# One layer of a hybrid decoder: attention scores, bias and maximum in one VectorE operation per head

### What is the reference?

```python
def swa_group(q, k, v, sinks, rel_bias):
    ...
    s = jnp.einsum("bnqhgd,bnkhd->bnhgqk", qb, kk).astype(jnp.float32) * (1.0 / math.sqrt(Dh))
    ...
    bias = jnp.transpose(bias.reshape(L, 2 * L, HK, G), (2, 3, 0, 1))
    prev_ok = (jnp.arange(nb)[:, None] > 0) | (jnp.arange(2 * L)[None, :] >= L)
    mask = in_window[None] & prev_ok[:, None, :]
    s = jnp.where(mask[None, :, None, None], s + bias[None, None], -jnp.inf)
    sink = sinks.astype(jnp.float32).reshape(HK, G)[None, None, :, :, None, None]
    m = jnp.maximum(jnp.max(s, axis=-1, keepdims=True), sink)
    p = jnp.exp(s - m)
    p = p / (jnp.sum(p, axis=-1, keepdims=True) + jnp.exp(sink - m))
    o = jnp.einsum("bnhgqk,bnkhd->bnqhgd", p.astype(vv.dtype), vv)
    return o.reshape(bsz, seq, D_ATTN)

def reference(...):
    ...
    u = rmsnorm(h, norm_mix_g[layer])
    proj = u @ w_in[layer]
    ...
    y_attn = rmsnorm(swa_group(q, k, v, attn_sinks[layer], rel_bias), attn_norm_g[layer])
    h = h + jnp.concatenate([y_ssd, y_attn], axis=-1) @ w_out[layer]
    h = h + moe_ffn(rmsnorm(h, norm_ffn_g[layer]), w_router[layer], b_router[layer],
                    w1[layer], b1[layer], w2[layer], b2[layer])
    return rmsnorm(h, norm_final_g)
```

### What does the change do?

The evacuation of q multiplies by `HD ** -0.5` as well. One `tensor_tensor_reduce` per head reads the score bank and the bias, writes the negated sum of both, and reduces it by minimum, starting from the negated sink, into the column of `nmax`. The exponential reads the negated scores with scale -1. The sink's exponential reads the sink with `nmax` as bias, one operation per head where one stood for the pair. The score banks are released by `nmax_made`, and the semaphore counts follow. The negated sinks are made once, ahead of the turns.

```diff
--- before.py
+++ after.py
@@ -216,9 +216,8 @@
         off += (4 * cols + 31) // 32 * 32
         return t
 
-    smax = small("smax", 32)
     nmax = small("nmax", 32)
-    sinkd = small("sinkd", 32)
+    neg_sinks = small("neg_sinks", 8)
     psums = small("psums", 32)
     esink = small("esink", 32)
     rden = small("rden", 32)
@@ -336,8 +335,8 @@
         tok_ps, tok_made, xs_made, bc_ps, decay_made, m_made, y_ps, y_read, state_made = map(
             sem, ("tok_ps", "tok_made", "xs_made", "bc_ps", "decay_made", "m_made", "y_ps",
                   "y_read", "state_made"))
-        sc_ps, sc_read, nmax_made, exp_made, pt_ps, pt_made, o_ps, o_read = map(
-            sem, ("sc_ps", "sc_read", "nmax_made", "exp_made", "pt_ps", "pt_made", "o_ps", "o_read"))
+        sc_ps, nmax_made, exp_made, pt_ps, pt_made, o_ps, o_read = map(
+            sem, ("sc_ps", "nmax_made", "exp_made", "pt_ps", "pt_made", "o_ps", "o_read"))
         ssq_made, mean_made, rms_made, normed = map(
             sem, ("ssq_made", "mean_made", "rms_made", "normed"))
         ms_made, rms_root = map(sem, ("ms_made", "rms_root"))
@@ -1336,14 +1335,17 @@
 
             def exps(a):
                 lo = P if a // 4 == 0 else 0
-                act.wait_ge(nmax_made, a + 1)
+                act.wait_ge(nmax_made, 2 * a + 2)
                 if a >= 2:
                     act.wait_ge(pt_ps, a - 1)
                 for i in range(2):
-                    A_(probs[a % 2][:, i, lo:], scores[a % 2][:, i, lo:], ACT.Exp,
+                    A_(probs[a % 2][:, i, lo:], scores[a % 2][:, i, lo:], ACT.Exp, scale=-1.0,
                        bias=nmax[:, 2 * a + i:2 * a + i + 1],
                        accum_out=psums[:, 2 * a + i:2 * a + i + 1]).then_inc(exp_made, 1)
-                A_(esink[:, 2 * a:2 * a + 2], sinkd[:, 2 * a:2 * a + 2], ACT.Exp).then_inc(exp_made, 1)
+                for i in range(2):
+                    col = slice(2 * a + i, 2 * a + i + 1)
+                    A_(esink[:, col], v["sinks"][:, 4 * i + a % 4:4 * i + a % 4 + 1], ACT.Exp,
+                       bias=nmax[:, col]).then_inc(exp_made, 1)
 
             def scan(c, q):
                 if q == 0:
@@ -1475,7 +1477,10 @@
                     dve.wait_ge(chunk_used, c + 1)
                     dve.wait_ge(dt_t_ps, 1)
                     for i in range(2):
-                        evac(q_t[:, 2 * (c - N_XBC - N_Z - 1) + i, :], bank[b + i][:, :])
+                        V.scalar_tensor_tensor(q_t[:, 2 * (c - N_XBC - N_Z - 1) + i, :],
+                                               bank[b + i][:, :], HD ** -0.5, rstd_row[:, :],
+                                               ALU.mult, ALU.mult).then_inc(proj_evac, 1)
+                        evacs[0] += 1
 
             for n in range(N_X):
                 for j in range(4):
@@ -1559,21 +1564,19 @@
                 lo = P if n == 0 else 0
                 s3 = psum[:, 4:6, 0:2 * P]
                 if a >= 2:
-                    dve.wait_ge(exp_made, 3 * (a - 1))
+                    dve.wait_ge(exp_made, 4 * (a - 1))
                 dve.wait_ge(sc_ps, a + 1)
-                V.scalar_tensor_tensor(scores[a % 2][:, :, lo:], s3[:, :, lo:], HD ** -0.5,
-                                       bias[:, j::4, lo:], ALU.mult, ALU.add).then_inc(sc_read, 1)
-                dve.wait_ge(sc_read, a + 1)
-                sl = slice(2 * a, 2 * a + 2)
-                step(V.tensor_reduce(smax[:, sl], scores[a % 2][:, :, lo:], AX.X, ALU.max))
-                step(V.tensor_tensor(smax[:, sl], smax[:, sl], v["sinks"][:, j::4], ALU.max))
-                step(V.tensor_tensor(sinkd[:, sl], v["sinks"][:, j::4], smax[:, sl], ALU.subtract))
-                V.tensor_scalar(nmax[:, sl], smax[:, sl], -1.0, None, ALU.mult).then_inc(nmax_made, 1)
+                for i in range(2):
+                    V.tensor_tensor_reduce(
+                        out=scores[a % 2][:, i, lo:], in0=bank[4 + i][:, lo:2 * P],
+                        in1=bias[:, 4 * i + j, lo:], scale=-1.0,
+                        scalar=neg_sinks[:, 4 * i + j:4 * i + j + 1], op0=ALU.add, op1=ALU.min,
+                        accum_out=nmax[:, 2 * a + i:2 * a + i + 1]).then_inc(nmax_made, 1)
 
             def softmax_out(a):
                 n, j = a // 4, a % 4
                 sl = slice(2 * a, 2 * a + 2)
-                dve.wait_ge(exp_made, 3 * a + 3)
+                dve.wait_ge(exp_made, 4 * a + 4)
                 step(V.tensor_tensor(rden[:, sl], psums[:, sl], esink[:, sl], ALU.add))
                 step(V.reciprocal(rden[:, sl], rden[:, sl]))
                 dve.wait_ge(o_ps, a + 1)
@@ -1620,6 +1623,7 @@
                 V.tensor_scalar(rms[:, 2 * c:2 * c + 2], ssq[:, 2 * c:2 * c + 2], 1.0 / 512, EPS,
                                 ALU.mult, ALU.add).then_inc(mean_made, 1)
 
+            step(V.tensor_scalar(neg_sinks[:, :], v["sinks"], -1.0, None, ALU.mult))
             dve.wait_ge(bias_loaded, 16)
             dve.wait_ge(cum_exp, 3)
             softmax_in(0)
@@ -1755,7 +1759,7 @@
                 n, j = a // 4, a % 4
                 lo = P if n == 0 else 0
                 if a:
-                    pe.wait_ge(sc_read, a)
+                    pe.wait_ge(nmax_made, 2 * a)
                 for i in range(2):
                     ps = slice(HD * i, HD * i + HD)
                     ins = MM(bank[4 + i][:, lo:256], q_t[ps, j, P * n:P * n + P],
@@ -1765,7 +1769,7 @@
             def attn_turn(a):
                 n = a // 4
                 blocks = (1,) if n == 0 else (0, 1)
-                pe.wait_ge(exp_made, 3 * a + 2)
+                pe.wait_ge(exp_made, 4 * a + 2)
                 if a:
                     pe.wait_ge(pt_made, a)
                 for i in range(2):
@@ -1861,7 +1865,7 @@
                     pe.wait_ge(tok_made, 2 * TT)
                     pe.wait_ge(m_made, 2 * TT)
                 elif k == 4:
-                    pe.wait_ge(sc_read, 16)
+                    pe.wait_ge(nmax_made, 32)
                 elif k == 6:
                     pe.wait_ge(pt_made, 16)
                 elif k == 2:
```

### Where does the old version spend its time?

The page is one execution under the profiler, slowest core; times in us unless marked ns, Lnnn a source line. Parts: engine busy times, 40 slices in busy tenths (PEclk is TensorE's granted clock), DMA queues, the critical chain, the costliest instruction groups (busy, mean ns, idle before and its releaser), DMA issues.

```text
span 1500.3 us, 21216 instructions
## 1 busy us (share of the span) xinstructions
PE 1437.8 (96%) x7130; PEld 1198.5 (80%) x7130; DVE 1244.2 (83%) x1257; ACT 985.3 (66%) x905; POOL 156.2 (10%) x96
## 2 busy tenths in 40 slices
PE   6998879899999999999999999999999999999996
PEld 4696769778888888888888888888888888888884
DVE  5553863779999999999999889999999999999986
ACT  5122662457777777777777777777777777777773
POOL 0000210001111111111111111111111111111101
PEclk9998989889999999999999999999999999999998
DMA  7732004579999999999999999999999999999954
GB/s 274 206 137 100 1 3 139 197 288 356 376 377 374 373 373 374 371 375 373 372 368 372 374 373 371 374 378 377 366 370 376 369 378 370 371 372 375 370 215 142
DMA packets 74096, 468.80 MB, mean 312 GB/s; under 512 B 9157, under 2 KB 11622, under 8 KB 22854
## 3 DMA queue, kind: packets, MB, share of 16 engines
q1 hardware_dynamic: 64982, 435.24, 76.1%
q0 software_dynamic: 9072, 33.03, 8.3%
HBM read 443.60 MB, written 24.64 MB: 312 GB/s over the span
## 4 chain that ended last, share of the span: by engine, by line
PE 88%; DVE 5%; DMA 3%; ACT 2%; issue 1%; POOL 0%; DVEq 0%; SPq 0%; ACTq 0%; POOLq 0%
PE psum L993 24%; PE psum L994 23%; PE psum L999 23%; DMA band_dram<-band_rows 2%; PE psum L1008 2%; PE psum L1672 2%; PE psum L1030 2%; PE psum L1673 2%; PE psum L1674 2%; PE psum L1038 2%; PE psum L1019 2%; PE psum L1693 1%; PE psum L1694 1%; PE psum L1695 1%; DMA xe<-u_dram,slot_token 0%
## 5 line engine op out<-in xcount | busy, mean ns | idle before, releaser
L565 DVE TENSOR_TENSOR w_lo<-ring,w_hi 128x2048 fp32r<-128x2048 f32 x384 | 876.0, 2288 | 103.0 <-ACT w_hi L556 102.6
L556 ACT ACTIVATE w_hi<-ring 128x2048 fp32r<-128x2048 f32 x384 | 735.5, 1916 | 158.4 <-PE psum L999 143.8
L993 PE MATMUL psum<-w_hi,xe_hi 128*128 128x512 f32 x1024 | 410.3, 401 | 0.9 <-issue 0.9
L994 PE MATMUL psum<-w_hi,xe_lo 128*128 128x512 f32 x1024 | 401.9, 392 | 0.0
L999 PE MATMUL psum<-w_lo,xe_hi 128*128 128x512 f32 x1024 | 276.2, 392 | 0.2 <-DVE w_lo L565 0.2
L999 PEld LDWEIGHTS psum<-w_lo,xe_hi 128*128 128x128 f32 x1024 | 192.7, 188 | 42.7 <-DVE w_lo L565 0.6
L993 PEld LDWEIGHTS psum<-w_hi,xe_hi 128*128 128x128 f32 x1024 | 193.0, 189 | 41.6 <-issue 1.7
L994 PEld LDWEIGHTS psum<-w_hi,xe_lo 128*128 128x128 f32 x1024 | 193.1, 189 | 39.5
L993 PE MATMUL psum<-w_hi,hid_hi 128*128 128x512 f32 x512 | 205.7, 402 | 1.4 <-DVE hid_lo L833 1.4
L994 PE MATMUL psum<-w_hi,hid_lo 128*128 128x512 f32 x512 | 200.0, 391 | 0.0
L999 PE MATMUL psum<-w_lo,hid_hi 128*128 128x512 f32 x512 | 137.2, 390 | 0.0
(11 more groups left out here) (247 smaller groups left out, 1482.6 us busy)
## 6 DMA issues: line engine op xcount, KB each, us to landing
ring<-stream SPq DMA_DIRECT2D x399, 1024.0 KB, 7.3
acc_dram<-h SPq DMA_DIRECT2D x5, 512.0 KB, 5.0
h<-x SPq DMA_DIRECT2D x1, 2048.0 KB, 10.3
u_dram<-u SPq DMA_DIRECT2D x4, 512.0 KB, 2.8
fin<-acc_dram SPq DMA_DIRECT2D x4, 512.0 KB, 6.9
y<-fin SPq DMA_DIRECT2D x4, 512.0 KB, 2.6
band_dram<-band_rows SPq DMA_DIRECT2D x1, 1532.0 KB
bias<-band_dram SPq DMA_DIRECT2D x1, 1024.0 KB, 5.6
```

The lines of the kernel that those rows point to most:

```text
L556: nc.scalar.activation(w_hi[parts][:, :], ring[ringslot][:, :], ACT.Copy).then_inc(hi_done, 1)
L565: nc.vector.tensor_tensor(w_lo[parts][:, :], ring[ringslot][:, :], w_hi[parts][:, :].bitcast(F32), ALU.subtract).then_inc(lo_done, 1)
L993: MM(outs[n], xh[:, k0 + i, :], wh[:, i, cols], start=(first and i == 0), stop=False)
L994: MM(outs[n], xl[:, k0 + i, :], wh[:, i, cols], start=False, stop=False)
```

### How long did it take before?

| | |
|---|---|
| time, median of 3 runs | 1498.83 us (1497.05 to 1498.95) |
| profiled execution: time | 1502.12 us |
| profiled execution: span | 1500.3 us |
| TensorE busy in the span | 1437.8 us (96%) |
| VectorE busy | 1244.2 us (83%) |
| ScalarE busy | 985.3 us (66%) |
| mean granted TensorE clock | 0.976 |

### What was predicted before the run?

No engine alone was taken to rule between 142.9 and 206 us; the chain changes hands. Of about 13 us on the path, 6 to 7 come free, less 1, so 5.5 us: predicted 1493.5 us, range 1488 to 1499.

### Faster or slower?

Run time stayed within half a per cent, down by 0.22%.

| | before | changed |
|---|---|---|
| time, median of 8 runs each | 1498.12 us (1496.84 to 1498.95) | 1495.46 us (1492.53 to 1497.52) |
| ratio to before | | 0.9978 (0.9968 to 0.9989) |
| profiled execution: time | 1502.12 us | 1493.94 us |
| profiled execution: span | 1500.3 us | 1492.0 us |
| VectorE busy in the span | 1244.2 us | 1228.6 us |

The kernel became 0.22% faster, 3.3 us by the ratio and 2.7 us by the two medians.

A forecast was written before the change was run, and what follows sets the result against it.

The forecast's parts named there:

- The price of the fused operation: Softmax turns, VectorE: two fused 128x256 passes per pair of heads would cost 0.84 us, or 1.2 us with dearer result columns.
- VectorE's busy time: Stretch from 142.9 to 206 us: VectorE would lose 14 to 20 us of its 52 busy us.
- ScalarE's: Same stretch: ScalarE would gain one tiny exponential per pair, 16 times 192 ns, 3.1 us.
- Half of that stays, so 6 to 7 us come free: Chain of the stretch: once fused, half of the five operations' time stays on the path, freeing 6 to 7 us.
- the five operations' 13 us: Per pair, two VectorE passes and three small operations: about 13 us on the path, 8.6 plus 4 to 5.
- what presses from behind: Same stretch: TensorE's 55 busy us and ScalarE's added work would together take 1 us off the gain.
- The gain should pass through whole: After the stretch: what follows starts from its end, DMA engines nearly idle (share 0.09), so all 5.5 us should arrive.
- The way to the other side: Fused operation about 1 us per head, later bank release, ScalarE's 3 us on the chain: 1502.5 us; slower by over 0.2%: 0.08.

### Why was the prediction right in its time, and where a step missed?

The main cause of the measured outcome: one fused pass per head took the softmax's VectorE work from 2.0 to 0.9 us per pair of heads, 16.0 us in all, and this shortened the path by only about 2 us, because TensorE's and ScalarE's own work and the scan's state chain stood less than 1 us per chunk behind. A chunk is four turns, and is measured from the division of the last turn ahead of it to that of its own last turn; chunk 0 starts with the bias load. Chunks 1 and 2, where the clock fell in neither trace, became 0.95 and 0.79 us shorter; chunk 0 about 0.5 us at a like clock; chunk 3, on whose chain no score work stood, 0.27 us longer by the second sink exponential. Measured: 1495.46 us against 1498.12, ratio 0.9978 (0.9968 to 0.9989), 3.3 us.

**The price of the fused operation: right.** Forecast were 0.84 to 1.2 us per pair, from a plain pass of 128x256 at 420 ns. Measured were 480 ns for the operation and 83 ns for the accumulator's readout, overlapping to 0.9 us per pair. The readout of 83 ns costs less than half of the 0.19 us allowed for.

**VectorE's busy time: right; ScalarE's: a little low.** 14 to 20 us less on VectorE were forecast, 16.0 came; 3.1 us more on ScalarE, 3.9 came: the two sink exponentials take 291 ns each, in part overlapped, where the one took 192.

**"Half of that stays, so 6 to 7 us come free": missed.** The forecast took the five operations' 13 us on the chain, halved them, and took off 1 us for what presses from behind on TensorE and ScalarE: 5.5 us. The 13 us were read rightly: summed over the pieces of the chain from the first score pass to the last division they are 13.9 us, 6.3, 4.6, 3.0 and 0 us in chunks 0 to 3. In the changed kernel 1.3 us are left, all in chunk 0. So not half but nearly all of the score work left the chain, 12.6 us, and some 10 us of other work moved in. The chain before shows why a share of a chain is not time to be won. In chunk 1 of the kernel before (the chain of waits: start, us, what) the score work holds 4.6 us:

```profile
161.70 0.69 DVE scores L1564
...
162.41 0.70 DVE smax L1568
...
163.13 0.28 DVE smax L1569
...
163.44 0.17 DVE sinkd L1570
...
163.63 0.91 DVE nmax L1571
...
170.19 0.70 DVE scores L1564
...
170.91 0.70 DVE smax L1568
...
171.63 0.17 DVE smax L1569
...
171.83 0.17 DVE sinkd L1570
...
172.03 0.07 DVE nmax L1571
```

In the changed kernel's chunks 1 and 2 it holds none, and they are still 17.86 and 17.87 us long. In chunk 2 TensorE holds 8.5 us, VectorE's state chain and division 4.7, ScalarE 3.6:

```profile
175.25 1.08 PE psum L1791 x8
176.33 0.45 PE psum L1778 x4
176.77 0.63 PE psum L1765 x4
177.40 0.44 PE psum L1816
177.84 0.90 PE psum L1821 x8
...
179.91 0.98 ACT probs L1342 x4
180.89 0.36 ACT esink L1347 x2
...
183.15 1.10 PE psum L1791 x8
184.25 0.45 PE psum L1778 x4
184.70 0.63 PE psum L1765 x4
185.33 1.03 PE psum L1832 x8
186.37 0.92 PE psum L1837 x4
187.28 0.88 PE psum L1841 x4
...
188.19 0.70 DVE state L1606
...
188.91 0.69 DVE state L1608
...
190.96 0.70 DVE y_tmp L1617
```

In chunk 1 4.6 us left the chain, and 3.6 us of other work moved in. Against 6 to 7 us taken to come free, less 1 us, about 2 us were won on the path: the deduction of 1 us for what presses from behind should have been over 4 us. With the score pass of one head of each pair left out, 16 fused operations fewer, these two chunks stayed at 17.86 us: nothing more was to be had there. With one addition of 0.69 us taken out of the scan's state chain in chunks 1 to 3, each chunk became 0.73 us shorter: that chain is on the path whole. With ScalarE's second sink exponential taken away, a chunk became 0.26 us shorter, so ScalarE's addition is on the path too, but for about 1 us in all at most.

**"The gain should pass through whole": not contradicted.** From the last division to the end the profiled executions took 1283.3 us before and 1284.0 us after.

**TensorE's clock: left out of the forecast.** Times of one and the same kernel differed by 5 us (1492.53 to 1497.52) with its mean granted clock (0.981 to 0.977), as much as the whole forecast gain. The range of 1488 to 1499 held this, the sum did not. The gain itself is not only a matter of the clock: when both kernels were run side by side on one chip, the five runs of the kernel before with a mean clock of 0.980 had a median of 1497.13 us and the six of the changed one 1494.55 us, 2.6 us apart. Over all runs at 0.980, whatever the chip, the medians are 1496.49 us (8 runs) and 1494.85 us (8 runs), 1.6 us apart. The path's 2 us lie between the two; what the ratio shows beyond them goes most likely with the clock, whose mean was 0.9788 over the 44 runs of the kernel before beside the experiments and 0.9795 over all 20 of the changed one. The profiled pair's difference of 8.2 us is the clock's for the most part: 3.6 us ahead of the change, 3.0 us of TensorE's work in chunk 3 and some 0.5 us in chunk 0.

**The way to the other side** had the fused operation cost as much as the five. It does not, but the coupling it named is there: with the old VectorE time put back ahead of the fused operations the kernel took 1506.31 us, 7 us above the kernel before, as TensorE waited four times more than before, 4.0 us in all, for the bank release that now comes with the maximum, and was granted less clock (0.975 on average). In the chunk free of a fall it was 0.47 us slower than the kernel before. With the same time behind them it took 1498.85 us, the time of the kernel before, and its chunk free of a fall took 18.45 us, between the 17.86 of the changed kernel and the 18.81 before.

What stays open: with half of the score pass left out, and with the second sink exponential left out, the medians rose to 1497.7 and 1497.8 us while chunks 1 to 3, where free of a fall of the clock, stayed equal or became shorter. Their runs had a lower mean clock (0.977 and 0.976 against 0.979 to 0.980). Their runs at 0.979 to 0.980 took 1494.2 to 1495.2 us, so the difference goes with the clock; why these kernels were granted less of it no run here shows.

### What carries over to other kernels?

Where three engines are each busy for over 60% of a stretch and the chain changes hands, the time that an engine holds on the chain is only an upper bound on what it can give back (13.9 us here, of which some 2 us were won): look for the next chain, and price its distance per repetition, before taking a share. Set apart the repetitions in which the engine holds nothing, as chunk 3 here. Fusing a two-pass reduction with its small follow-ups into one pass with an accumulator is worth it (2.0 to 0.9 us here), but the buffer is then released only by the last of the fused results, so keep other work of that engine behind the pass and not ahead of it. When the effect is a few us, compare repeated stretches of the traces (here chunks of four turns, which repeat within 0.02 us where the clock does not fall) and read the granted clock beside every total and every stretch.

### What did the runs show of the hardware?

- The fused sum, negation and minimum with accumulator took 348 ns for 128x128 and 480 ns for 128x256: 132 ns for 128 more elements, so some 216 ns of the price are fixed. The plain scores pass took 420 ns for 256 elements and 681 ns for 512, 261 ns for 256 more, so some 159 ns are fixed. The Trainium skill, "VectorE: DVE Perf Modes", section "The TRN2 errata — SBUF-src ops pay a fixed extra latency per instruction", says that VectorE operations that read SBUF cost more by a fixed amount each. These read one input from PSUM and one from SBUF, and the trace agrees as far as a large fixed part goes; how much of it is extra no run here shows.
- The result column of the fused operation comes by a separate readout of 83 ns on VectorE. On ScalarE such a readout took about 0.2 us.
- A kernel with less work can be slower by the granted clock: ratio 0.9994 with one ScalarE operation of 0.2 us per pair fewer, 0.9975 with it, intervals of 0.001 on each side, at a mean clock of 0.976 and 0.979. A fall of the clock inside the turns (a 4 us slice at 0.57 to 0.61) came with a chunk 0.8 to 1.5 us longer than the one before it (19.23 against 18.45 us, 20.72 against 19.28, 19.14 against 17.60).
- TensorE busy 3.2 of 5.0 us was followed by a fall of the clock in one trace and by none in another, at the same place of the program.
